# Memory-attention queries: token-major products, ScalarE sums of squares, and a DMA transpose per unit

**Profile.** One profiled execution on the slowest core, in us unless ns is written; L12 is line 12 of the kernel. 1 busy time (PEld: TensorE's weight loads), 2 busy tenths in 40 slices (PEclk: granted clock), 3 DMA queues, 4 the chain that ended last, 5 costly groups with the idle time before them and its releaser, 6 DMA issues.

```text
span 2940.1 us, 46040 instructions; the slowest of 8 cores (2927.4 to 2940.1 us)
## 1 busy us (share of the span) xinstructions
PE 2890.3 (98%) x15938; PEld 1407.3 (48%) x15938; DVE 1006.1 (34%) x1658; ACT 1279.3 (44%) x2194; POOL 207.0 (7%) x298
## 2 busy tenths in 40 slices
PE   6999999999999999999999999999999999999999
PEld 3555555444444444444445555554544444444444
DVE  3344444233343422122213444442334444221211
ACT  5577776233561432134116777751426514320110
POOL 1211000001000001000000000000010000000000
PEclk9999999999999999999999999999999999999999
DMA  7999502547323645685552312223552226444222
GB/s 167 95 120 125 68 14 32 74 65 83 37 32 44 200 116 144 166 196 128 139 95 31 47 25 33 34 37 47 85 65 30 51 41 222 120 132 163 98 81 100
DMA packets 272767, 262.88 MB, mean 89 GB/s; under 512 B 78330, under 2 KB 225440, under 8 KB 272544
## 3 DMA queue, kind: packets, MB, share of 16 engines
q0 software_dynamic: 169312, 153.65, 33.1%
q1 hardware_dynamic: 102304, 105.93, 14.2%
q10 hardware_dynamic: 928, 0.35, 0.0%
HBM read 293.99 MB, written 50.86 MB: 117 GB/s over the span
## 4 chain that ended last, share of the span: by engine, by line
PE 94%; ACT 2%; issue 2%; DMA 1%; DVE 1%; ACTq 0%; POOL 0%; DVEq 0%; POOLq 0%
PE bank L1004 76%; PE bank_tr L1004 6%; PE bank L1080 4%; PE bank L1064 4%; PE bank L915 3%; DMA W<-w_br_conv 1%; DMA W<-w_in 1%; PE bank_tr L915 1%; PE bank_tr L1031 1%; PE bank L1068 0%; ACT sq L1176 0%; ACT pb L1210 0%; PE bank L1019 0%; ACT tmp L1200 0%; DVE tmp L1432 0%
## 5 line engine op out<-in xcount | busy, mean ns | idle before, releaser
L1004 PE MATMUL bank<-R,W 128*128 128x512 bf16 x4400 | 1036.6, 380 | 3.3 <-DVE VYC L1465 3.3
L1004 PEld LDWEIGHTS bank<-R,W 128*128 128x128 bf16 x4400 | 425.1, 98 | 485.5 <-issue 6.1
L1210 ACT ACTIVATE pb<-bank,bias_all,key_scale 128x512 bf16<-128x512 f32 (+3 forms) x640 | 440.5, 712 | 170.4 <-PE bank L1064 103.7
L1004 PE MATMUL bank<-VYC,W 128*128 128x512 bf16 (+1 forms) x1600 | 363.0, 370 | 1.5 <-DMA W<-w_br_conv 1.3
L1004 PE MATMUL bank<-R,VYC 128*128 128x512 bf16 x1472 | 328.6, 379 | 0.0
L1250 ACT ACTIVATE tmp<-bank 128x512 f32<-128x512 f32 x176 | 104.9, 597 | 466.0 <-PE bank L1004 465.8
L1216 ACT ACTIVATE tmp<-bank 128x512 f32<-128x512 f32 x192 | 114.5, 597 | 439.9 <-PE bank L1004 439.7
L1465 DVE TENSOR_TENSOR VYC<-bank,tmp 128x512 bf16<-128x512 f32 x176 | 121.2, 691 | 458.1 <-PE bank L1004 389.5
L1004 PEld LDWEIGHTS bank<-VYC,W 128*128 128x128 bf16 x1600 | 156.2, 98 | 179.1 <-issue 4.2
L1080 PE MATMUL bank<-VYC,pb 128*128 128x129 bf16 x2176 | 229.2, 220 | 7.0 <-DVE tmp L1375 4.4
L1080 PEld LDWEIGHTS bank<-VYC,pb 128*128 128x128 bf16 x2176 | 171.5, 98 | 133.8 <-issue 8.8
(11 more groups left out here) (136 smaller groups left out, 2419.0 us busy)
## 6 DMA issues: line engine op xcount, KB each, us to landing
W<-w_in POOLq DMA_DIRECT2D x63, 512.0 KB, 9.4
xt<-x SPq DMA_DIRECT2D x52, 512.0 KB, 6.3
Q<-out SPq DMA_DIRECT2D x64, 256.0 KB, 3.5
out<-Q SPq DMA_DIRECT2D x64, 256.0 KB, 2.6
VYC<-w_fg POOLq DMA_DIRECT2D x24, 512.0 KB, 6.7
W<-w_fo POOLq DMA_DIRECT2D x24, 512.0 KB, 4.6
W<-w_fu POOLq DMA_DIRECT2D x22, 512.0 KB, 5.8
VYC<-w_fu POOLq DMA_DIRECT2D x22, 512.0 KB, 4.2
```

The lines of the kernel that those rows point to most:

```text
L1004: m = nc.tensor.matmul(out, lhsT=l, rhs=r, start=(i == 0), stop=(i == len(pairs) - 1))
L1210: act(out=pbs[place[step]][:, c0:512], in_=bank[place[("qk", k)]][:, c0:512], func=AF.Exp, scale=key_scales(h, j // 4)[:, j % 4:j % 4 + 1] ...
```

**Old kernel.**

- median of 3 runs: 3147.76 us (2935.07 to 3274.93)
- profiled execution, its own time: 2941.61 us
- its span, slowest core (of 2927.4 to 2940.1): 2940.1 us
- TensorE busy: 2890.3 us (98%)
- ScalarE busy: 1279.3 us (44%)
- VectorE busy: 1006.1 us (34%)
- GpSimd busy: 207.0 us (7%)
- chain that ended last: TensorE 94%, ScalarE 2%, issue 2%

**Reference program.**

```python
def rms_norm(x, g):
    xf = x.astype(jnp.float32)
    y = xf * lax.rsqrt(jnp.mean(xf * xf, axis=-1, keepdims=True) + EPS)
    return (y * g.astype(jnp.float32)).astype(x.dtype)

def memory_cross_attention(q, mem_n, w_mem_kv, q_g, k_g):
    b, s = q.shape[0], q.shape[1]
    kv = mem_n @ w_mem_kv
    k = kv[..., :XA_WIDTH].reshape(b, -1, XA_HEADS, XA_HEAD_DIM)
    v = kv[..., XA_WIDTH:].reshape(b, -1, XA_HEADS, XA_HEAD_DIM)
    q = rms_norm(q, q_g)
    k = rms_norm(k, k_g)
    logits = jnp.einsum('bshd,bmhd->bhsm', q, k,
                        preferred_element_type=jnp.float32) / math.sqrt(XA_HEAD_DIM)
    p = jax.nn.softmax(logits, axis=-1).astype(v.dtype)
    return jnp.einsum('bhsm,bmhd->bshd', p, v).reshape(b, s, XA_WIDTH)
```

**Change tried.** The queries of the memory attention are computed with tokens on the partitions: the stationary operand is a block of 128 tokens of the normed input, the moving one the 256 weight columns of the head. ScalarE squares them with its accumulator, which gives a sum per token; Ln and Exp work on 4 columns per unit. VectorE multiplies the products by the inverse root, broadcast along the columns, into a bf16 tile of 128x1024, and one DMA transpose per unit turns it to channels on partitions. The gain of the query norm is multiplied into that of the keys. Products and norm of a unit stand two units ahead of its logits, in place of one; two units are woven into the end of the convolution's merge.

```diff
 def xq_norm(b, hx, T):
     k = ("xq", b, hx, T)
-    return [("ss", k), ("rln", k), ("rs", k)] + [("kqn", ("xq", b, hx, c, T)) for c in range(2)]
+    return [("rln", k), ("rs", k)] + [("kqn", ("xq", b, hx, c, T)) for c in range(2)] + [("qtr", k)]
...
-        if n < len(seq):
-            chunk += xq_products(b, *seq[n])
+        if n + 1 < len(seq):
+            chunk += xq_products(b, *seq[n + 1])
...
-        if n < len(seq):
-            chunk += xq_norm(b, *seq[n])
+        if n + 1 < len(seq):
+            chunk += xq_norm(b, *seq[n + 1])
...
-        chunks += weave(merge[:28], order_mem(b), 1) + weave(merge[28:], [xq_products(b, 0, 0), xq_norm(b, 0, 0)], 1)
+        chunks += weave(merge[:27], order_mem(b), 1) + weave(merge[27:], [xq_products(b, 0, 0), xq_norm(b, 0, 0), xq_products(b, 0, 1), xq_norm(b, 0, 1)], 1)
...
+        elif kind == "kqn" and k[0] == "xq" and k[3] == 0:
+            k = (k[0], k[1], k[2], k[4])
+            take(("xqt", k), "xqt", next_of("xqt", (0, 1)), ("qtr", k))
+            take(("xqd", k), "xqd", next_of("xqd", range(4)), ("xqk", k[1:] + (1,)))
...
+                elif kind == "qtr":
+                    e.wait_ge(*at("kqn", k[:3] + (1,) + k[3:]))
+                    e.wait_ge(*at("mm", ("proj", "fox", k[1], 7, 3)))
+                    free = before[("xqd", k)]
+                    if free:
+                        e.wait_ge(*at(*free))
+                    s, value = qtr_value[k]
+                    nc.sync.dma_start_transpose(out=xq_tile(k).rearrange("p (a b) -> p a b", a=8),
+                                                in_=xnbs[place[("xqt", k)]][:]).then_inc(s_qtr[s], 16)
...
+                    if what == "xq":
+                        _, b, hx, c, T = k
+                        w = chunks_of(k)[0]
+                        e.wait_ge(s_w[w_place[w]], w_value[w])
+                        for i in range(2):
+                            t0 = T * 512 + (2 * c + i) * 128
+                            for kc in range(KC):
+                                m = nc.tensor.matmul(out[:, i * 256:(i + 1) * 256], lhsT=H(b)[:, kc, t0:t0 + 128],
+                                                     rhs=chunk_tile(w)[:, kc, :], start=(kc == 0), stop=(kc == KC - 1))
+                        m.then_inc(sem["mm"], 1)
+                        continue
...
-                    e.wait_ge(*at("kqn", ("xq", b, hx, 1, T)))
-                    group(bank[place[step]], [(xa_kT[:, 2 * hx + c, mc * 128:(mc + 1) * 128],
-                                               xq_tile(hx)[:, c, tcols(T)]) for c in range(2)], sem["xqk"])
+                    e.wait_ge(*turned_xq(("xq", b, hx, T)))
+                    xq = xq_tile(("xq", b, hx, T)).rearrange("p (t c n) -> p c t n", t=4, c=2)
+                    group(bank[place[step]], [(xa_kT[:, 2 * hx + c, mc * 128:(mc + 1) * 128], xq[:, c])
+                                              for c in range(2)], sem["xqk"])
...
+                        for i in range(2):
+                            m = act(out=sqs[c][:, i * 256:(i + 1) * 256],
+                                    in_=bank[place[("mm", k)]][:, i * 256:(i + 1) * 256], func=AF.Square,
+                                    accum_out=sums[:, 2 * c + i:2 * c + i + 1])
+                        m.then_inc(sem["sq"], 1)
...
+                    if k[0] == "xq":
+                        sums = xq_sums(k)
+                        e.wait_ge(*at("sq", k[:3] + (1,) + k[3:]))
+                        act(out=sums, in_=sums, func=AF.Ln, scale=1.0 / 256, bias=EPS).then_inc(sem["rln"], 1)
+                        continue
...
+                    if k[0] == "xq":
+                        sums = xq_sums(k)
+                        act(out=sums, in_=sums, func=AF.Exp, scale=-0.5).then_inc(sem["rs"], 1)
+                        continue
...
-                        dst, g, n = xq_tile(hx)[:, c, tcols(T)], col(34 + c), 512
...
+                        sums = xq_sums(u)[:, 2 * c:2 * c + 2]
+                        nc.vector.tensor_tensor(
+                            out=xnbs[place[("xqt", u)]][:, c * 512:(c + 1) * 512].rearrange("p (a b) -> p a b", a=2),
+                            in0=bank[place[("mm", k)]].rearrange("p (a b) -> p a b", a=2),
+                            in1=sums.unsqueeze(2).to_broadcast([128, 2, 256]), op=ALU.mult).then_inc(sem["kqn"], 1)
```

More of the change, by code:

```diff
@@ L510, in first_slot @@
     def first_slot(k):
-        return k[2] == 0 and k[-1] == 0
+        return k[2] == 0 and k[-1] < 2
     begun = set()
@@ L523, in build_program @@
         elif kind == "ss":
-            ring = {"kq": ("S", (0, 1, 2)), "mk": ("mss", (6,)), "xq": ("mss", (6,)) if first_slot(k) else XA_RING}[k[0]]
+            ring = {"kq": ("S", (0, 1, 2)), "mk": ("mss", (6,))}[k[0]]
             take(step, "bank", next_of(*ring), ("rln", k))
@@ L556, in build_program @@
             take(step, "xnb", next_of("xnb", (0, 1)), ("dtr" if turned_by_dma(k) else "tr", k))
+        elif kind == "sq" and k[0] == "xq":
+            if k[3] == 0:
+                take(step, "xs", next_of("xs", range(3)), ("kqn", k[:3] + (1,) + k[4:]))
         elif kind == "sq":
-            end = ("ss", k[:-1]) if k[0] == "mk" else ("ss", (k[0], k[1], k[2], k[4])) if k[0] == "xq" else ("ss", k)
+            end = ("ss", k[:-1]) if k[0] == "mk" else ("ss", k)
             take(step, "sq", next_of("sq", (0, 1)), end)
@@ L561, in build_program @@
             end = k if k[0] == "kq" else k[:3] + (1,) + k[3:]
-            if k[0] != "kq" or k[3] == 1:
+            if k[0] == "mk" or k[0] == "kq" and k[3] == 1:
                 take(step, "tmp", next_of("tmp01", (0, 1)), ("kqn", end))
+        elif kind == "kqn" and k[0] == "xq" and k[3] == 0:
+            k = (k[0], k[1], k[2], k[4])
+            take(("xqt", k), "xqt", next_of("xqt", (0, 1)), ("qtr", k))
+            take(("xqd", k), "xqd", next_of("xqd", range(4)), ("xqk", k[1:] + (1,)))
         elif kind == "xlln":
@@ L592, in build_program @@
             dtr_value[k] = (s, dtr_count[s])
+    qtr_value = {}
+    qtr_count = [0] * 2
+    for kind, k in steps:
+        if kind == "qtr":
+            s = place[("xqt", k)]
+            qtr_count[s] += 16
+            qtr_value[k] = (s, qtr_count[s])
     ytr_value = {}
@@ L629, in semaphore @@
             return es.enter_context(nc.semaphore(name))
-        sem = {kind: semaphore("s_" + kind) for kind in per_kind if kind not in ("part", "xload", "yload", "x1st", "ost", "dtr", "ytr")}
+        sem = {kind: semaphore("s_" + kind) for kind in per_kind if kind not in ("part", "xload", "yload", "x1st", "ost", "dtr", "ytr", "qtr")}
         s_dtr = [semaphore(f"dtr{i}") for i in range(2)]
         s_ytr = [semaphore(f"dyt{i}") for i in range(2)]
+        s_qtr = [semaphore(f"dqt{i}") for i in range(2)]
         s_w = {p: semaphore(f"dw{p[0]}{p[1]}") for ps_ in W_PLACES for p in ps_}
@@ L649, in turned, with turned_xq @@
             return s_ytr[s], value
+        def turned_xq(k):
+            s, value = qtr_value[k]
+            return s_qtr[s], value
         def transposed(i):
@@ L683, in build_program @@
         ones_bf = sb("ones_bf", [128, 128], BF16)
-        cols = sb("cols", [128, 39], F32)
+        cols = sb("cols", [128, 41], F32)
+        xss = sb("xss", [128, 12], F32)
         key_scale = sb("key_scale", [128, 2 * NT], F32)
@@ L752, in key_scales, with xq_tile, xq_sums @@
             return key_scale[:, (h % 2) * NT + T * 4:(h % 2) * NT + T * 4 + 4]
-        def xq_tile(hx):
-            c0 = 8192 + (hx % 2) * 4096
-            return VYC[:, c0:c0 + 4096].rearrange("p (a b) -> p a b", a=2)
+        def xq_tile(k):
+            c0 = 8192 + place[("xqd", k)] * 1024
+            return VYC[:, c0:c0 + 1024]
+        def xq_sums(k):
+            s = place[("sq", k[:3] + (0,) + k[3:])]
+            return xss[:, 4 * s:4 * s + 4]
         def tcols(T):
@@ L863, in sync_program @@
                 e.wait_ge(s_ytr[s], ytr_count[s])
+                e.wait_ge(s_qtr[s], qtr_count[s])
         def pool_program(e):
@@ L947, in operands @@
                     _, b, f, which, T = k
-                elif what == "xq":
-                    _, b, hx, f, T = k
                 elif what in ("gate", "proj"):
@@ L973, in tensor_program @@
                         out = out[:, 0:NMEM]
-                    pairs = operands(k)
+                    pairs = operands(k) if what != "xq" else []
                     first = done_of.get(k, 0)
@@ L1009, in tensor_program @@
                         tiles, n = [("sq", k)], 512
-                    elif k[0] == "mk":
+                    else:
                         tiles, n = [("sq", k + (c,)) for c in range(2)], NMEM
-                    else:
-                        tiles, n = [("sq", k[:3] + (c,) + k[3:]) for c in range(2)], 512
                     e.wait_ge(s_ones, 2)
@@ L1173, in scalar_program @@
                     e.wait_ge(*at("mm", k))
+                    if k[0] == "xq":
+                        _, b, hx, c, T = k
```

(24 more changed lines are left out.)

**Predicted.** The prediction took the memory stage to be bound by TensorE. It summed -14 (ones-matmuls) + 2 (short products) + 8 (late landings) = -4 us on 2940, so 2936 us, range 2918 to 2970.

**Outcome.** About level: a run takes 0.22% more time than it did.

The changed kernel takes 1.0022 times the time of the kernel before (95% interval 1.0014 to 1.0030, over 20 executions of each): about 6.5 us slower on 2937. A program on all eight cores is in some executions disturbed on one die (four cores) or both, which gives the scattered upper times (the plain medians are 3019.88 and 2937.22 us), so ratios are of undisturbed executions and the spans given further down are of undisturbed dies. The profiled execution took 2944.82 us. Mean span of its eight cores: 2938.0 us, against 2931.9 in the profile before.

A forecast was written before the change was run, and what follows sets the result against it.

The forecast's parts named there:

- The bound: Memory stage: TensorE bounds it, its unit repeating every 6.07 us with hardly a gap, idle 2 us in 110.
- The gain of the removed ones-matmuls: TensorE, memory stage: two ones-matmuls fall away per unit, 0.43 us each unit, 13.8 us over 32 units.
- the dearer short products: TensorE: thirty-two 256-column product matmuls replace sixteen of 512, with twice the weight loads, adding 0 to 3 us in all.
- The way to the transpose's issue: From the start of a unit's products through squares, softmax passes, Ln, Exp and scalings: ends near 9.9 us.
- The landing: DMA transpose of a unit: lands 6.2 us after issue in the median, 3.5 to 22.8, so near 16.1 us.
- the steady loss a unit that I feared: At the median landing TensorE would wait 1.4 us over two periods, 0.7 us a unit, more than the 0.43 saved.
- 8 us for late landings: Memory stage: allowance of 8 us in the sum for TensorE waiting on transposes that land late.
- my rule that logits are wanted after two periods plus a unit's products: Logits need the transpose after two periods of 5.64 us plus 3.46 us of products, at 14.7 us.
- The way in which it could end slower: Transposes collide with weight loads in a third of units, waiting 7 us each: about 3003 us; slower by over 2%: 0.06.

**Why the prediction was wrong.**

The main cause of the measured outcome: on the slowest core, TensorE waits 16.1 us for DMA transposes that land late beside weight loads, and loses about 5.9 us more at half clock after four of these waits. This outweighs the 11.8 us that the change saves. The other cores wait 12.1 to 17.5 us, and not all of them lose clock. With the transposes still running but the logits not waiting for them, the kernel took 0.9964 (0.9948 to 0.9980) of the time before; as changed, it takes 1.0022.

I forecast 2936 us, a little under the 2940 of the profile, and it came out 0.22% slower than before. Point by point:

- **The bound.** TensorE bound in the memory stage: right. A unit went from 6.07 to 5.70 us, TensorE gapless where no transpose was late.
- **The gain of the removed ones-matmuls, 13.8 us, and the dearer short products, 0 to 3 us.** Right in size: 0.43 us a unit less 0.04 to 0.06 for the products leaves 0.37, or 11.8 us. The working for the products was wrong, though. I set eight 256-column matmuls, 0.95 us, against half of sixteen long ones, but they stream a quarter of the columns. Against a quarter, 0.9 us, they would have come out 0.18 us dearer a unit, about 6 us in all. That 0 to 3 us held was luck. The Trainium skill, page "TensorE: Matmul & The Clock Gate", section "Wait — 56ns, not 53.3ns?", gives each matmul at full clock about 2.5 ns over its columns; sixteen more matmuls a unit would by my estimate from that page cost 0.04 us, and the trace agrees with 3.49 against 3.45 us.
- **The way to the transpose's issue, 9.9 us.** Right: 9.6 us (products at 793.98, issue at 803.6).
- **The landing, 6.2 us in the median.** Too long for this stage: 3.3 us in the median and 3.0 alone. I took it from transposes of a later stretch (900 to 1300 us), where the DMA share is 0.57 against 0.31 here; that this difference makes them slower is likely, but not tested. At 3.0 us a transpose lands 2.3 us ahead of the logits (9.6 + 3.0 = 12.6, wanted at 14.9), so the steady loss a unit that I feared does not exist. The one of 4.9 us brought no wait, that of 6.5 us brought one of 1.2.
- **8 us for late landings: the step that failed.** The term was sized at half of the 16.1 us measured, and no row stood behind it: it was put between no wait and the steady 0.7 us a unit (22 us) of a median landing. Weight loads follow each other at the start of a stage (764.97, 766.70, 774.55) and delay consecutive transposes to 10.4 and 9.3 us. And my rule that logits are wanted after two periods plus a unit's products does not hold at the end of the stage. There, no products stand in between. The transpose issued at 850.9 us is wanted at 852.85, so even 3.1 us would have been late by about 1.1; with a weight load beside it TensorE waited 4.23 us.
- **The clock: left out of the sum.** I priced a wait at its own length. After four of the slowest core's seven waits the granted clock was near half for a few us, which cost 5.9 us. The Trainium skill, same page, section "HAM oscillation — how this bites in real kernels", tells of DMA waits after which matmuls start at the low clock; the trace agrees here, with 0.58 granted between 784 and 788 us after a wait of 2.53 us, but not everywhere, as another core kept 1.00 after a wait of 3.55 us.
- **The way in which it could end slower, 77 us if transposes collide with weight loads in a third of the units and wait 7 us each.** The mechanism was the one that acted, in 7 of 32 units and for 2.3 us each on average: the room in the order hid the rest of each delay. A transpose that took 10.4 us cost a wait of 2.07 us.

With 16 for 8 and 6 for the clock, the same sum gives -14 + 2 + 16 + 6 = +10 us, as that core's two spans show (+10.2); the mean span of the eight cores rose by 6.1 us, and the time by 6.5. That the wait and not the products or the traffic is at fault was then shown: without transposes 0.9954 of the time before (0.9919 to 0.9990), with transposes unread 0.9964, and with the logits one unit further behind the products 2929.07 us in the profile against 2944.82 of the changed kernel and 2941.61 of the kernel before, waits 1.9 us instead of 16.1. That weight loads delay the transposes was shown by taking some away: without those of three of the four heads, a transpose that had taken 9.3 us landed in 3.5. This took the waits to 9.3 us and the ratio to 0.9996 (0.9981 to 1.0012).

**What to carry to other kernels.**

A DMA that enters a chain between two matmul groups is to be priced by its landing beside the heaviest transfer that can run with it, not by its median, and the room is to be read at the ends of a pipelined stage too, where the filling work is missing. Here 3 us landings became 6 to 10 us, and one more unit of lead gave the gain back. A stall of TensorE can also cost more than its length: four of seven on the slowest core were followed by a few us at half clock, and none of eleven on another.

**What the runs showed of the hardware that was not expected.**

- A transpose of 128x1024 bf16 within SBUF lands in 3.0 to 3.1 us alone, and in up to 10.7 us when two 512 KB weight loads are issued within about 2 us of it. TensorE's waits for `w_in` were no longer for it, 6.4 us with the transposes running and unread and 7.3 before.
- On core 5, the slowest, TensorE's granted clock fell from its upper to its lower level after waits of 2.28, 2.53, 2.72 and 4.23 us, and not after 2.07, 1.22 and 1.05 us; after the 2.72 us wait it fell only when the first four matmuls had run. On core 3 it stayed at 1.00 after waits of 2.98 and 2.90 us, and on core 6 after one of 3.55, so the length of the wait alone does not tell. Between 788 and 792 us, after the first of the long waits, it stood at 1.00 again.
- Twice the weight loads of TensorE's stationary operand (98 ns each, beside 109 ns from one 256-column matmul to the next, 3.49 us by 32) stayed hidden: the products took 3.49 us a unit instead of 3.45.
